# Two gated feed-forward blocks: the last 192 hidden columns as plain products ahead of the Strassen-like ones, x transposed before it is combined, and the sums of x on VectorE

**Profile.** How to read it: one execution, slowest core, us unless ns; L and a number is a source line. 1 busy time by engine, 2 the same in 40 slices (tenths; PEclk the granted TensorE clock), 3 DMA queues, 4 the chain that set the end, 5 groups by cost and what they waited for, 6 DMA issues and landing times.

```text
span 1823.1 us, 22019 instructions
## 1 busy us (share of the span) xinstructions
PE 1744.1 (96%) x8062; PEld 1420.8 (78%) x8062; DVE 1114.2 (61%) x1405; ACT 709.3 (39%) x1262; POOL 695.9 (38%) x535
## 2 busy tenths in 40 slices
PE   4999999999999999999999998599999999999997
PEld 3788888887788878887888786478888888778886
DVE  5665656664558784424556667666556655466877
ACT  4423333333353553433444455343323333244453
POOL 6564544553354110108010201845445544255311
PEclk7999999999999999999999999699999999999999
DMA  4124332232863354432110256123332342385362
GB/s 162 47 87 130 107 103 94 87 108 95 275 213 97 113 178 129 126 105 81 47 58 13 70 177 194 45 85 112 93 104 87 100 137 82 106 293 158 100 218 91
DMA packets 155739, 214.65 MB, mean 118 GB/s; under 512 B 8752, under 2 KB 94960, under 8 KB 155632
## 3 DMA queue, kind: packets, MB, share of 16 engines
q1 hardware_dynamic: 148352, 186.96, 32.2%
q10 hardware_dynamic: 6288, 23.07, 3.6%
q0 software_dynamic: 992, 3.21, 0.5%
HBM read 161.17 MB, written 52.04 MB: 117 GB/s over the span
## 4 chain that ended last, share of the span: by engine, by line
PE 84%; DVE 6%; POOL 3%; issue 3%; ACT 2%; DMA 1%; ACTq 0%; SPq 0%; POOLq 0%; DVEq 0%
PE ps L1795 15%; PE ps L1797 15%; PE ps L1796 14%; PE ps L1854 7%; PE ps L1855 7%; PE ps L1856 7%; PE ps L1884 4%; PE ps L1886 4%; PE ps L1885 4%; PE ps L1994 2%; PE ps L2102 1%; PE ps L2104 1%; PE ps L2103 1%; PE ps L1962 1%; PE ps L1977 1%
## 5 line engine op out<-in xcount | busy, mean ns | idle before, releaser
L1795 PE MATMUL ps<-xg,ring 128*128 128x512 f32 (+1 forms) x1232 | 491.0, 399 | 18.8 <-DVE ring L1043 8.5
L1797 PE MATMUL ps<-xg,ring 128*128 128x512 f32 (+1 forms) x1232 | 486.1, 395 | 0.0
L1796 PE MATMUL ps<-xg,ring 128*128 128x512 f32 (+1 forms) x1232 | 482.3, 392 | 0.0
L1795 PEld LDWEIGHTS ps<-xg,ring 128*128 128x128 f32 (+1 forms) x1232 | 230.6, 187 | 72.2 <-DVE ring L1043 12.2
L1797 PEld LDWEIGHTS ps<-xg,ring 128*128 128x128 f32 (+1 forms) x1232 | 230.3, 187 | 57.8
L1796 PEld LDWEIGHTS ps<-xg,ring 128*128 128x128 f32 (+1 forms) x1232 | 230.4, 187 | 54.3
L1854 PE MATMUL ps<-ring 128*128 128x512 f32 (+1 forms) x616 | 241.5, 392 | 1.1 <-DVE ring L1055 1.1
L1855 PE MATMUL ps<-ring 128*128 128x512 f32 (+1 forms) x616 | 240.8, 391 | 0.0
L1856 PE MATMUL ps<-ring 128*128 128x512 f32 (+1 forms) x616 | 240.4, 390 | 0.0
L643 ACT ACTIVATE ring<-t_sum 128x512 fp32r<-128x512 f32 (+1 forms) x176 | 109.2, 622 | 316.1 <-PE ps L1797 190.4
L1557 POOL TENSOR_TENSOR u_a<-hst 128x512 f32<-128x512 f32 (+1 forms) x44 | 76.0, 1728 | 276.4 <-DVE hst L1151 276.4
(11 more groups left out here) (186 smaller groups left out, 2714.1 us busy)
## 6 DMA issues: line engine op xcount, KB each, us to landing
st_op<-hd_dram SPq DMA_DIRECT2D x140, 256.0 KB, 2.7
raw<-in_w_gate_dram SPq DMA_DIRECT2D x20, 1024.0 KB, 6.5
raw<-in_w_up_dram SPq DMA_DIRECT2D x20, 1024.0 KB, 5.4
raw<-in_w_in_dram SPq DMA_DIRECT2D x40, 512.0 KB, 3.9
hd_dram<-u_b SPq DMA_DIRECT2D x60, 256.0 KB, 6.4
raw<-in_w_out_dram SPq DMA_DIRECT2D x24, 512.0 KB, 3.6
hd_dram<-hst SPq DMA_DIRECT2D x40, 256.0 KB, 6.5
hd_dram<-u_a SPq DMA_DIRECT2D x40, 256.0 KB, 6.4
```

What stands on the lines that cost most here:

```text
L1795: pe.matmul(acc, hi[:, a, :], x_hi, start=(a == 0 and not more), stop=False, skip_group_check=more)
L1796: pe.matmul(acc, hi[:, a, :], x_lo, start=False, stop=False, skip_group_check=more)
L1797: mm = pe.matmul(acc, lo[:, a, :], x_hi, start=False, stop=(a == HALF_D - 1), skip_group_check=more)
```

**Starting point.**

| | before |
|---|---|
| median of 3 runs | 1826.11 us (1825.75 to 1826.7) |
| the profiled execution's own time | 1824.93 us |
| its span in the trace | 1823.1 us |
| PE (TensorE matmul) busy | 1744.1 us, 96% of the span, 8062 instructions |
| DVE (VectorE) busy | 1114.2 us, 61% |
| ACT (ScalarE) busy | 709.3 us, 39% |
| POOL (GpSimd) busy | 695.9 us, 38% |
| PE's share of the chain of work that ended last | 84% |
| PE busy in 0 to 30, 30 to 60, 60 to 90, 90 to 120 us | 12.47, 21.90, 27.39, 30.00 us |

**Reference program.**

```python
# x (1, 1024, 1024) f32, D_FF = 64 * ceil(8 * 1024 / (3 * 64)) = 2752
def rmsnorm(x, g):
    return x * lax.rsqrt(jnp.mean(x * x, axis=-1, keepdims=True) + RMS_EPS) * g

def swiglu(h, w_gate, w_up, w_down):
    return (jax.nn.silu(h @ w_gate) * (h @ w_up)) @ w_down

x = x + 0.5 * rmsnorm(swiglu(rmsnorm(x, g_ffn1_pre), w1_gate, w1_up, w1_down), g_ffn1_post)
h = rmsnorm(x, g_mix_pre)
z = h @ w_in                    # pooling channels, q, k, v
x = x + rmsnorm(mixer(z) @ w_out, g_mix_post)     # pooling and dilated window attention
x = x + 0.5 * rmsnorm(swiglu(rmsnorm(x, g_ffn2_pre), w2_gate, w2_up, w2_down), g_ffn2_post)
```

**Change tried.**

- The last 192 columns of gate and of up leave the 7-product scheme. They become three plain tiles: X (128 gate columns), Y (128 up columns) and Z (64 gate and 64 up columns together), each with both halves of x as two products of 24 matmuls. The first half of x is multiplied by X, Y and Z ahead of the first Strassen-like product, the second half by Z, X, Y behind the fourth. Up's 64 rows of Z are moved to partition 0 by a DMA. In the down projection these columns become the first of the 11 inner steps, padded to 2 x 128 rows with zeros.
- The second half of x (A21 and A22) is transposed whole, four tiles of 1024 columns; the first half is copied out of PSUM after its transpose (ScalarE, or the copy is kept). S3, S2, S1 and S4 are then made by VectorE from the transposed data, and ScalarE and VectorE split them. The 20 tile transposes of before and GpSimd's 16 sums go.
- The orders of the engines at the start of both blocks are rewritten to suit; the first gain and the identity are loaded on ScalarE's queue.

```diff
-PAIRS, PROD, HALF_D = 11, 7, DT // 2
-PW = [P] * (PAIRS - 1) + [(FF - 2 * P * (PAIRS - 1)) // 2]
-UNITS = 2 * PAIRS
+GP, PAIRS, PROD, HALF_D = 10, 11, 7, DT // 2
+UNITS = 2 * GP
+TAIL0 = 2 * P * GP
+TAIL = FF - TAIL0 - P
+X_T, Y_T, Z_T = range(3)
+FIRST_G = [(X_T, 0), (Y_T, 0), (Z_T, 0)], [(Z_T, 1), (X_T, 1), (Y_T, 1)]
+M_FRONT = 4
+TURN2_AFTER = {0: 0, 1: 1, 3: 2, 4: 3}
...
# GpSimd
-            def combo(p, o, i):
...
-                if o == OP_S1:
-                    a = pool.tensor_tensor(s1_nat[:, i, :], x2[:, l], x2[:, h], ALU.add)
...
+            def tail_sums(p):
+                for x, (a, op, b) in enumerate(U_SUMS):
...
+                    pool.tensor_tensor(tail_operand(4 + x), tail_operand(a), tail_operand(b),
+                                       ALU.add if op == "+" else ALU.subtract).then_inc(u_done, 1)
...
# VectorE
+            def split(p, i):
+                q, bank = Q_FFN[p] + HT + i, TURN2_BANK[i]
+                dve.wait_ge(xhi_done, q + 1)
+                dve.wait_ge(xcopy_done, HT * p + i + 1)
+                hi = x_split(q, 0)
+                for b, dst in enumerate(x_split(q, 1)):
+                    dve.tensor_tensor(dst, x_turned(bank, b), hi[b].bitcast(F32), ALU.subtract)
...
+                dve.tensor_tensor(s_sum(OP_S3, i), y0[:, i, 0:HALF], ps[:, bank, :], ALU.subtract).then_inc(s3_done, 1)
+                dve.wait_ge(s3_done, HT * p + i + 1)
+                dve.tensor_tensor(s_sum(OP_S2, i), ps[:, bank + 1, :], s_sum(OP_S3, i), ALU.subtract).then_inc(xlo_done, 1)
+            def s_14(p, i):
+                dve.wait_ge(xlo_done, Q_FFN[p] + HT + i + 1)
+                dve.tensor_tensor(s_sum(OP_S1, i), s_sum(OP_S2, i), s_sum(OP_S1, i), ALU.add).then_inc(s14_done, 1)
+                dve.tensor_tensor(s_sum(OP_S4, i), s_sum(OP_S4, i), s_sum(OP_S2, i), ALU.subtract).then_inc(s14_done, 1)
...
+            def first_steps(p):
+                lo_g(p, 0)
+                split(p, 0)
+                s_14(p, 0)
+                lo_g(p, 1)
+                tail_times_up(p, Y_T, 0)
+                lo_g(p, 2)
+                split(p, 1)
+                s_14(p, 1)
+                lo_g(p, 3)
+                tail_times_up(p, Z_T, 0)
+                split(p, 2)
+                s_14(p, 2)
+                lo_g(p, 4)
+                split(p, 3)
+                s_14(p, 3)
+                lo_g(p, 5)
+                s_lo(p, OP_S3)
...
             def last_mixed():
-                lo_g(1, 0)
-                lo_g(1, 1)
                 x_norm(Q_FFN[1] + 5, g_pre_r)
                 evac_mix(2)
-                lo_g(1, 2)
-                lo_g(1, 3)
                 scale_y(R_MIX + 6, g_post_r)
+                lo_tail(1, Y_T)
                 scale_y(R_MIX + 7, g_post_r)
                 x_new(R_MIX + 6)
                 x_new(R_MIX + 7)
+                lo_tail(1, Z_T)
                 x_norm(Q_FFN[1] + 6, g_pre_r)
                 x_norm(Q_FFN[1] + 7, g_pre_r)
-                for x in S_AFTER[1][1]:
-                    combo_lo(1, *x)
...
# ScalarE, before the first product of the kernel
             for i in range(HT):
-                x_hi(i, (0, 2, 4, 0)[i])
-            hi_g(0, 0)
+                if i == HT - 1:
+                    hi_tail(0, X_T)
+                x_hi(i, TURN1_BANK[i])
+                if i < HT - 1:
+                    x_copy(i, TURN1_BANK[i])
+            hi_tail(0, Y_T)
...
# TensorE
+            def tail_product(p, t, half):
...
+                for a in range(DT):
+                    o = ((OP_A11, OP_A12), (OP_A21, OP_A22))[half][a // HALF_D]
+                    x_hi, x_lo = xg[:, o, 0, a % HALF_D, :], xg[:, o, 1, a % HALF_D, :]
+                    pe.matmul(acc, hi[:, a, :], x_hi, start=(a == 0), stop=False)
+                    pe.matmul(acc, hi[:, a, :], x_lo, start=False, stop=False)
+                    mm = pe.matmul(acc, lo[:, a, :], x_hi, start=False, stop=(a == DT - 1))
+                mm.then_inc(used, 1)
...
+                    if (n, k) == (0, 0):
+                        pe.wait_ge(tail_done, 4 * p + 1)      # in product(): the bank of Y, first half
...
             def gate_up(p):
-                for s in range(G_STEPS):
-                    product(p, s)
...
-                    for x in S_AFTER[p].get(s, ()):
-                        turn_combo(p, *x)
+                for t, half in FIRST_G[0]:
+                    tail_product(p, t, half)
+                    if t in TURN2_AFTER:
+                        turn_second(p, TURN2_AFTER[t])
+                for m in range(M_FRONT):
+                    product(p, m)
+                    if m + 3 in TURN2_AFTER:
+                        turn_second(p, TURN2_AFTER[m + 3])
+                for t, half in FIRST_G[1]:
+                    tail_product(p, t, half)
+                for m in range(M_FRONT, M_STEPS):
+                    product(p, m)
```

More of the change, by code:

```diff
@@ L66 @@
 POSTS = len(POST_LIST)
[L68 to L85, removed]
+TURN2_AFTER = {0: 0, 1: 1, 3: 2, 4: 3}
+TURN1_BANK, TURN2_BANK = (4, 0, 2, 6), (2, 6, 2, 6)
+S_LIST = [(o, i) for o in (OP_S3, OP_S1, OP_S2, OP_S4) for i in range(HT)]
+S_NO = {x: i + 1 for i, x in enumerate(S_LIST)}
+N_S = len(S_LIST)
 B11, B12, B21, B22 = range(4)
@@ L249, in layer_program @@
         xg = over(0, "xg", [P, 7, 2, HALF_D, HALF], F32R)
-        s1_nat = over(96, "s1_nat", [P, HT, HALF])
-        xn_67 = over(104, "xn_67", [P, 2, D])
+        tail_w = [over(kb, f"tail_w{kb}", [P, 2, D], F32R) for kb in (96, 104, 64)]
+        up_rows0 = over(76, "up_rows0", [P, HALF])
+        xn_67 = over(48, "xn_67", [P, 2, D])
         uu = over(112, "uu", [P, 2, 2, HALF])
@@ L317, in layer_program @@
         mix_fin = sem("mix_fin")
-        combo_done = sem("combo_done")
-        sT_done = sem("sT_done")
+        s3_done = sem("s3_done")
+        s14_done = sem("s14_done")
+        xcopy_done = sem("xcopy_done")
+        tail_in = [sem(f"tail_in{t}") for t in range(3)]
+        tail_act = sem("tail_act")
+        up_in = sem("up_in")
+        tail_done = sem("tail_done")
+        pad_done = sem("pad_done")
         shi_done = sem("shi_done")
@@ L509, in _, with load_tail @@
         def _(sp):
+            def load_tail(p, t):
+                if p:
+                    sp.wait_ge(lo_done, G0[1] + t - RAW_SLOTS + 1)
+                dst = raw[:, t, :].rearrange("p (a f) -> p a f", a=DT)
+                for c, name in enumerate((("gate",), ("up",), ("gate", "up"))[t]):
+                    w = io[f"w{p + 1}_{name}"].rearrange("(a p) f -> p a f", p=P)
+                    if t == Z_T:
+                        sp.dma_start(dst[:, :, c * TAIL:(c + 1) * TAIL], w[:, :, TAIL0 + P:FF]).then_inc(tail_in[t], 16)
+                    else:
+                        sp.dma_start(dst, w[:, :, TAIL0:TAIL0 + P]).then_inc(tail_in[t], 16)
@@ L528, in gate_up, with store_h @@
+            def store_h(p, j):
+                sp.wait_ge(h_out, 16 * PROD * (PAIRS * p + j + 1))
+                for x in sorted(H_OF):
+                    if x < 4:
+                        sp.wait_ge(h_done, 4 * (GP * p + j) + x + 1)
+                    else:
+                        sp.wait_ge(u_done, 5 * (PAIRS * p + j + 1) + x - 3)
+                    sp.dma_start(hd[H_OF.index(x), j + 1, :, :], h_operand(x)).then_inc(h_out, 16)
             def gate_up(p):
+                load_unit(p, 0)
+                load_unit(p, 1)
+                store_tail(p)
@@ L596, in load_x0 @@
                 sp.dma_start(y_tile(i), io["x"][i * P:(i + 1) * P, :]).then_inc(x0_in[i], 16)
-            load_x0(0)
-            sp.dma_start(ident[:, :], io["ident"]).then_inc(ident_in, 16)
-            for i in range(1, HT):
+            for i in range(HT):
                 load_x0(i)
-            load_unit(0, 0)
-            load_unit(0, 1)
+            for t in range(3):
+                load_tail(0, t)
             for i in range(HT, NT):
@@ L610, in _ @@
             project()
-            load_unit(1, 0)
-            load_unit(1, 1)
+            for t in range(3):
+                load_tail(1, t)
             gate_up(1)
@@ new lines, in s_hi @@
+            def s_hi(p, o):
+                for i in range(HT):
+                    if o in (OP_S2, OP_S3):
+                        act.wait_ge(xlo_done, Q_FFN[p] + HT + i + 1)
+                    else:
+                        act.wait_ge(s14_done, 2 * (HT * p + i) + (1 if o == OP_S1 else 2))
+                    if i == 0 and o != OP_S3:
+                        act.wait_ge(used, G0[p] + TAIL_AT[(Z_T, 1) if o == OP_S1 else (Y_T, 1)] + 1)
+                    if i == 0 and o == OP_S1:
+                        act.wait_ge(tail_done, 4 * p + 2)
+                    act.activation(xg[:, o, 0, :, i * P:(i + 1) * P], s_sum(o, i).rearrange("p (a c) -> p a c", a=HALF_D),
+                                   ACT.Copy).then_inc(shi_done, 1)
@@ new lines, in silu_tail @@
+            def silu_tail(p, t, half):
+                act.wait_ge(used, G0[p] + TAIL_AT[t, half] + 1)
```

(200 more changed lines are left out.)

495 lines of the change are left out of this document (214 added, 281 removed).

**Forecast.** TensorE, busy for 96% of the span, was taken to bound the kernel. Work removed 21 us, first block's idle time 9 and second's 5 sum to 35 us, shaded to 33: 1793 us, range 1778 to 1808 us.

**Effect.** The edit saved 3.3% of the run time.

The changed kernel takes 1765.33 us (median of 4 runs, 1763.53 to 1767.25) against 1825.93 us before: a ratio of 0.9669, 95% interval 0.9652 to 0.9685. The profiled execution took 1763.64 us, with a span of 1761.2 us.

The account below looks back on a forecast made before the run.

Parts of the forecast that it names:

- Work removed: In gate and up, 24 fewer matmuls (5.7 us) and 48 fewer transposes (4.9 us) per block save 21 us for both.
- Idle time at the two starts: Of some 34 us of TensorE waits and slow products at the blocks' starts, 9 us and 5 us come back.
- a loss of 3 us for ScalarE's copies: First block: ScalarE's copies ahead of the first product take about 3 us off most of 12 us regained.
- the second block's term: Second block's start: new waits of 10 to 15 us against 18 us before, counted as 5 us of gain.
- New waits of 10 to 15 us: Second block: about eight VectorE operations of 0.95 us stand ahead before Y's bank comes free, so TensorE waits.
- The rival: VectorE, with more sums and low parts, makes TensorE wait over 21 us longer at the starts: about 1832 us; slower 0.05.

**Why the prediction was wrong in size and right in direction.**

**The main cause.** Gate and up of each block have a start stretch (from the block's first product to the first product of its third unit), in which x is still being transposed, split and summed beside the products, and a rest, in which TensorE had no idle time (385.1 us busy of 385.1). The last 192 columns left the rest and went to the start, where TensorE had stood idle or run at half clock behind the other engines' queues. As the last pair of units they cost 168 matmuls per block at TensorE's full pace; without them the rest is 37.8 us shorter per block, 75.6 us in all (385.1 to 347.4 us twice). As plain tiles they lie in the start stretches, which grew by only 18.8 us in all (139.5 to 158.3 us), though TensorE has 28 us more to do in each. That other queues set the length of the start is shown: with 126 of the tiles' matmuls left out, 28.8 us of TensorE's time, the kernel took 1763.6 us (those of the first half of x) or 1762.0 us (those of the second half) against 1765.3 us. The matmuls of either half alone are nearly free there. Whether both could be left out at no gain was not tried. The room is nearly used up: TensorE's own work now makes up 74.7 us of stretches of 77.3 and 81.1 us.

**The second condition.** The start has this much room only since GpSimd's sums of x left it. With 16 sums of the same size per block put back into GpSimd's queue the changed kernel took 1794.1 us, 28.8 us more; with the 16 placed earlier, 1782.8 us. Both the order in GpSimd's queue and the slowing of VectorE beside GpSimd show there; their shares are open. In the old order the same step is worth less: with the sums cut to 8 columns the old kernel took 1809.5 us, and with the sums on VectorE but all else as before 1826.4 us, no gain, since VectorE's queue then delayed the same weight sums. So neither way of taking the sums off GpSimd gives the result alone. No run has the new orders with the columns left in the last pair of units, so what the orders give without the tiles is not shown.

**Work removed: the sum held, its place did not.** The forecast was 24 matmuls and 48 transposes fewer per block, 21 us in all. The counts are right (8062 to 7918 matmul instructions, transposes included). But it priced all of TensorE's work alike. The part at full pace lost 168 matmuls per block and the start gained 144, and these 144 are not paid at 0.229 us each.

**Idle time at the two starts: the term that failed.** The forecast counted some 34 us of waits and slow products before (its parts, 12 us in the first block and 18 in the second, make 30) and 14 us of it back: 12 less 3 in the first block, 5 in the second. At 0.229 us a matmul and 0.1025 us a transpose (12 in 1.23 us), TensorE's work in a start stretch was 46.7 us before (168 and 80) and 74.7 us after (312 and 32); so the stretches lost 18.7 and 27.5 us before and 2.5 and 6.3 us after: 37.3 us came back, 16.1 and 21.2. Of these, 25.8 us are idle time (29.7 us before, 3.9 after, the length less TensorE's busy time). The other 11.5 us are mostly the half clock, by estimate: three products of before took 5.1 to 5.3 us and not 2.84, at a granted clock of 0.50 to 0.52. Ahead of the first products, where 8.2 of the 34 us stood, another 0.9 and 1.7 us were gained; for the first block a loss of 3 us for ScalarE's copies was forecast there.

Two readings made the second block's term too small. New waits of 10 to 15 us were expected ahead of the bank of Y, the second plain tile, which the first Strassen-like product needs; the wait was 1.8 us. The eight operations of VectorE ahead of it were priced well (6.1 us, against eight times 0.95). But TensorE's way to that point was put at 17 us, 72 matmuls at full pace; it took 22.2 us (1111.48 to 1133.72), with 16 transposes, a wait of 1.9 us for the second tile's weights and half clock for a while behind it (granted clock 0.88 from 1120.05 to 1133.72). That alone takes 5 us off the wait. And the loss of before was read as 18 us, which two waits (10.6 and 5.1 us) and one slow product make up; the second start stretch alone lost 27.5 us, with waits of 10.6, 3.9 and 2.8 us and two slow products in it. Its granted clock was 0.81 before and 0.98 after, since most of the idle time that it fell behind had gone.

**The rival** (VectorE, with 16 more sums per block, holds TensorE up by over 21 us) did not come about: VectorE is busy 118.6 us in the two start stretches, against 92.8 before, and holds TensorE up for less. With GpSimd loaded again VectorE was busy 150.1 us there, and about half of the gain was lost.

The Trainium skill says in "Perfetto Trace Analysis", Optimization Strategy, that a kernel can have regimes with different most-contended engines and that interleaving them can pay; the traces agree: two starts at 0.87 and 0.81 of the clock, with TensorE idle for 11.0 and 18.7 us, took in work of a part that had no idle time.

**What to carry to other kernels.**

Price work by the stretch in which it runs: first find the stretches that run at another engine's pace (leave out part of the bottleneck engine's work there and see whether the time moves), then move independent work of the paced part into them, even in a form that needs no fewer operations. Here that test was made only in the changed kernel. Read a wait back to the first in-order queue that stood still: the names "VectorE" and "ScalarE" in the waits here hid GpSimd's sums. And price an operation of VectorE by its rows beside the same neighbours, not by a mean over the span: the mean of 0.95 us for the low parts mixes rows of 0.68 us with rows of up to 1.78 us beside GpSimd.

**What the runs showed of the hardware.**

A VectorE operation of 128 x 512 float32 with both inputs in SBUF took 0.68 us with GpSimd idle (the changed kernel, at 37.98 us) and 1.75 us while GpSimd ran two-input operations (the same kernel with 16 more sums on GpSimd, at 37.20 us); with one input in PSUM it took 0.67 to 0.69 us either way. The two of the four sums per tile that read the transposed x in PSUM escape that slowing. The Trainium skill, "GPSIMD Engine Reference", Specifications, says that GpSimd's SBUF interfaces are shared with VectorE and contend with its instructions that have two SBUF inputs; the traces agree, and the factor of 2.6 is theirs.

The granted clock fell to one half (from 2.4 to 1.2 GHz) behind some of TensorE's idle stretches: before the change the product behind the wait of 4.74 us took 5.26 us instead of 2.84, at a granted clock of 0.50 (42.34 to 47.60); after it the product at 43.77, with no idle time ahead, took 2.76 us at a granted clock of 1.00.
